# Expert weights in two gathers per tile, decay rows asked for earlier, 20 chunks of x1 read with the outputs

### What does this kernel compute?

```python
h   = rmsnorm(x, norm1_g) * (1.0 + scale1) + shift1
zg, z, xbc, dt_raw = split(h @ w_in + b_in)
y_a = gmlp_mixer(zg, ...)                # chunked spatial gating
y_b = ssd_mixer(z, xbc, dt_raw, ...)     # bidirectional chunked state space scan
x   = x + gate1 * (concat([y_a, y_b]) @ w_out)
h   = rmsnorm(x, norm2_g) * (1.0 + scale2) + shift2
x   = x + gate2 * hier_moe(h)            # 2 of 32 experts for each token
return rmsnorm(x, final_g)
# one expert: (silu(t @ w1[e]) * (t @ w3[e])) @ w2[e], w1 and w3 1024 x 256, w2 256 x 1024
```

### Which lines change?

The scratch of the expert weights becomes two tensors, and each tile's weights are gathered in two pieces. The piece of w1 and w3 (w13) waits for the first product (p_H) of the tile five before; the piece of w2 waits for its last product (p_Y). Weights of tiles 0 and 4 are asked for ahead of the list of token rows. SyncE issues the third and fourth quarter of the decay rows before the steps of the jobs. The combine's gather buffers yg move into the place of the expert weights, 20 instead of 16 buffers hold chunks of x1, and these are read at every fourth tile from tile 10 on, instead of every fifth. Semaphores are renamed to suit.

```diff
-    wc_d = dsc("wc_s", [32 * 128, 6144], BF16)
+    wc13_d = dsc("wc13_s", [32 * 128, 4096], BF16)
+    wc2_d = dsc("wc2_s", [32 * 128, 2048], BF16)
...
-    NG = 4
+    NG = 5
     xc = [Z.take("xc%d" % i, [128, D], F32) for i in range(4 * NG)]
-    yg = [Z.take("yg%d" % i, [128, 2, D], BF16) for i in range(4)]
+    yg = [nc.alloc_sbuf_tensor_at("yg%d" % i, [128, 2, D], BF16, offset=A.lo + 4096 * i) for i in range(4)]
...
+                if n >= 0 and i < LB:
+                    rrload(i + 1, 2)
+                if n >= 0 and i < LB and s < 3:
+                    rrload(i + 1, 3)
                 if s == 0 and (p - 1, 8) in STEPS:
                     after_job((p - 1, 8))
-                if n >= 0 and i < LB:
-                    rrload(i + 1, 2)
                 if (p, s) in STEPS:
                     after_job((p, s))
-                if n >= 0 and i < LB and s < 3:
-                    rrload(i + 1, 3)
...
-                e.wait_ge(*d_wt[j % NSTR].to(j // NSTR + 1))
+                e.wait_ge(*d_w13[j % NSTR].to(j // NSTR + 1))
...
+                e.wait_ge(*d_w2[j % NSTR].to(j // NSTR + 1))
...
-        for n in range(NTL):
-            if n == 1:
-                g.wait_ge(*v_li.to(4))
-                for i in range(2):
-                    g.wait_ge(d_h2[i], 16 * NCH // 2)
-                g.wait_ge(g_ms, 4)
-                rows(0)
-                rows(1)
-                rows(2)
-            if n >= 1:
-                rows(n + 2)
+
+        def w13(n):
+            if n < NTL:
+                t = t_no(n)
+                if n >= NSTR:
+                    g.wait_ge(*p_H.to(n - NSTR + 1))
+                g.indirect_dma_start(out=wt[n % NSTR][:, 0:4096], out_offset=None, in_=wc13_d[:, :], in_offset=IOA(ap=IDXW[:, t:t + 1], axis=0),
+                                     bounds_check=bW, oob_is_err=False).then_inc(d_w13[n % NSTR].sem, 16)
+
+        def w2(n):
             if n < NTL:
                 t = t_no(n)
                 if n >= NSTR:
                     g.wait_ge(*p_Y.to(n - NSTR + 1))
-                g.indirect_dma_start(out=wt[n % NSTR][:], out_offset=None, in_=wc_d[:, :], in_offset=IOA(ap=IDXW[:, t:t + 1], axis=0),
-                                     bounds_check=bW, oob_is_err=False).then_inc(d_wt[n % NSTR].sem, 16)
+                g.indirect_dma_start(out=wt[n % NSTR][:, 4096:6144], out_offset=None, in_=wc2_d[:, :], in_offset=IOA(ap=IDXW[:, t:t + 1], axis=0),
+                                     bounds_check=bW, oob_is_err=False).then_inc(d_w2[n % NSTR].sem, 16)
+        for n in (0, NSTR - 1):
+            w13(n)
+            w2(n)
+        g.wait_ge(*v_li.to(4))
+        for i in range(2):
+            g.wait_ge(d_h2[i], 16 * NCH // 2)
+        g.wait_ge(g_ms, 4)
+        rows(0)
+        rows(1)
+        for n in (1, 2, 3):
+            w13(n)
+            w2(n)
+            if n < 3:
+                rows(n + 1)
+        for m in range(1, NTL - 3):
+            rows(m + 3)
+            w13(m + 4)
+            if m >= 3:
+                w2(m + 2)
+        w2(NTL - 1)
...
-            if j >= 10 and j % 5 == 0 and (j - 10) // 5 < 4 * NG:
-                xload((j - 10) // 5)
+            if j >= 10 and j % 4 == 2 and (j - 10) // 4 < 4 * NG:
+                xload((j - 10) // 4)
```

More of the change, by code:

```diff
@@ L946, in build_nc @@
         for h in range(2):
-            pieces.append((wc_d[n * 128:(n + 1) * 128, h * 2048:(h + 1) * 2048], w13p[n * 128:(n + 1) * 128, h * 2048:(h + 1) * 2048]))
-        pieces.append((wc_d[n * 128:(n + 1) * 128, 4096:6144], w2p[n * 128:(n + 1) * 128, :]))
+            pieces.append((wc13_d[n * 128:(n + 1) * 128, h * 2048:(h + 1) * 2048], w13p[n * 128:(n + 1) * 128, h * 2048:(h + 1) * 2048]))
+        pieces.append((wc2_d[n * 128:(n + 1) * 128, :], w2p[n * 128:(n + 1) * 128, :]))
     NPB = 28
@@ L1658, in build_nc @@
     d_hs = [Again(d_wx[0], 32, 16)] + [Again(i, 16, 16) for i in d_wx[1:]] + [Again(d_z, 128, 16)]
-    d_wt, d_yg = [Again(i, 0, 16) for i in sems("d_wt", NSTR)], [Again(i, 0, 16) for i in sems("d_yg", 4)]
-    d_xc = [Again(i, 8 * NCH, 16) for i in d_xs + d_B]
+    d_w13, d_w2 = [Again(i, 0, 16) for i in sems("d_w13", NSTR)], [Again(i, 0, 16) for i in sems("d_w2", NSTR)]
+    d_yg = [Again(d_w2[i].sem, 16 * (NTL // NSTR), 16) for i in range(4)]
+    NJ = [16 * ((len(JL) + 1 - i) // 2) for i in range(2)]
+    d_xc = [Again(i, 8 * NCH, 16) for i in d_xs + d_B] + [Again(d_jb[0], NJ[0], 16)]
     d_ys = [Again(i, 8 * NCH, 16) for i in d_y] + [Again(i, 32 * NT, 16) for i in d_C]
-    d_o = [Again(i, 32 * NT, 16) for i in d_hT] + [Again(i, 128, 16) for i in d_wo]
+    d_o = [Again(i, 32 * NT, 16) for i in d_hT] + [Again(i, 128, 16) for i in d_wo] + [Again(d_jb[1], NJ[1], 16)]
     d_g2, d_fg = Again(d_c, 96, 16), Again(d_c2, 96, 16)
```

### Where does the old version spend its time?

How to read it: one execution, slowest core, us unless ns; L and a number is a source line. 1 busy time by engine, 2 the same in 40 slices (tenths; PEclk the granted TensorE clock), 3 DMA queues, 4 the chain that set the end, 5 groups by cost and what they waited for, 6 DMA issues and landing times.

```text
span 2147.2 us, 35207 instructions; the slowest of 8 cores (2104.5 to 2147.2 us)
## 1 busy us (share of the span) xinstructions
PE 1576.3 (73%) x10244; PEld 824.1 (38%) x10244; DVE 1383.2 (64%) x2154; ACT 1029.6 (48%) x1673; POOL 418.0 (19%) x616
## 2 busy tenths in 40 slices
PE   0768979788875699998999999995158788798000
PEld 0434545444433344444444444442124344344000
DVE  4337778777856467778777777768624344344798
ACT  5357767766654355555465555552023233233221
POOL 0000000000001011121112111110144444454552
PEclk9798999999976799999999999997579899899655
DMA  8887887766689657756665676551187767666598
GB/s 236 188 156 189 218 223 208 182 165 179 155 209 195 183 145 167 162 141 144 157 168 138 155 164 155 128 123 60 54 283 242 245 232 256 226 214 201 181 313 308
DMA packets 189324, 399.97 MB, mean 186 GB/s; under 512 B 75473, under 2 KB 91857, under 8 KB 183651
## 3 DMA queue, kind: packets, MB, share of 16 engines
q1 hardware_dynamic: 142388, 250.44, 36.0%
q0 software_dynamic: 46752, 147.28, 32.2%
HBM read 452.26 MB, written 166.21 MB: 288 GB/s over the span
## 4 chain that ended last, share of the span: by engine, by line
PE 38%; DVE 19%; DMA 18%; issue 12%; SPq 4%; POOL 4%; ACT 4%; DVEq 1%; POOLq 0%; ACTq 0%
DMA wt<-wc_s,IDXW 10%; PE PS L1123 9%; PE PS L1217 8%; PE PS L1788 5%; PE PS L355 3%; DMA RR<-cs_s 2%; PE PS L1806 2%; PE PS L371 2%; SPq L1042 2%; DMA adab<-w_ada 2%; DMA jb<-w_ada 2%; DVE xc L1902 1%; DVE cyf L1438 1%; DVE xc L1914 1%; PE PS L1140 1%
## 5 line engine op out<-in xcount | busy, mean ns | idle before, releaser
L1123 PE MATMUL PS<-wz,hTc 128*128 128x512 bf16 x1536 | 364.8, 380 | 13.9 <-DVE rsw L1312 11.2
L1788 PE MATMUL PS<-wt,hsT 128*128 128x512 bf16 x760 | 200.5, 411 | 83.5 <-DMA wt<-wc_s,IDXW 83.5
L1123 PEld LDWEIGHTS PS<-wz,hTc 128*128 128x128 bf16 x1536 | 148.7, 98 | 191.0 <-issue 20.0
L355 PE MATMUL PS<-hT,winx 128*128 128x512 bf16 x768 | 193.2, 400 | 12.6 <-ACT pre L605 7.9
L1820 ACT ACTIVATE hsT<-PS 128x1024 bf16<-128x1024 bf16 x95 | 97.2, 1023 | 152.6 <-PE PS L1779 151.5
L1842 DVE TENSOR_TENSOR yst<-PS,gate_bc 128x1024 bf16<-128x1024 f32 x95 | 116.2, 1225 | 65.8 <-PE PS L1806 55.9
L1834 DVE COPY aT<-PS 128x256 bf16<-128x256 bf16 x95 | 27.7, 292 | 181.0 <-PE PS L1797 170.3
L1881 POOL DMA_INDIRECT wt<-wc_s,IDXW x95 | 95.0, 1000 | 221.8 <-PE PS L1779 165.7
L1788 PEld LDWEIGHTS PS<-wt,hsT 128*128 128x128 bf16 x760 | 73.5, 103 | 167.3 <-issue 108.4
L1533 POOL TENSOR_SCALAR RS<-ST 128x1 f32<-128x1 f32 x32 | 13.5, 423 | 635.7 <-ACT junk L1287 635.7
L387 PE MATMUL PS<-RR,gT 116*128 116x256 bf16 x512 | 92.7, 297 | 52.1 <-DMA RR<-cs_s 34.6
(11 more groups left out here) (301 smaller groups left out, 3402.6 us busy)
## 6 DMA issues: line engine op xcount, KB each, us to landing
wc_s<-w13p POOLq DMA_DIRECT2D x64, 512.0 KB, 9.5
ys_s<-yst SPq DMA_DIRECT2D x95, 256.0 KB
xin<-x SPq DMA_DIRECT2D x32, 512.0 KB, 7.4
jb<-w_ada SPq DMA_DIRECT2D x32, 512.0 KB, 4.8
y_s<-yt SPq DMA_DIRECT2D x32, 512.0 KB
wc_s<-w2p POOLq DMA_DIRECT2D x32, 512.0 KB, 8.4
yv<-y_s SPq DMA_DIRECT2D x32, 512.0 KB, 12.0
xr<-x SPq DMA_DIRECT2D x32, 512.0 KB, 6.4
```

The source lines that it names most:

```text
L355: ins = e.matmul(bk(j % 2), lhsT=winx[:, k, j * 128:(j + 1) * 128], rhs=hT[p % 2][:, k, :], start=(k == 0), stop=(k == 7))
L1123: e.matmul(bk(b + n), lhsT=hTc[c % 3][:, k, :], rhs=wz[:, k, c0:c0 + 512], start=(k == 0), stop=False)
L1788: ins = e.matmul(bk(2 + j % 2), lhsT=hsT[j % 3][:, k, :], rhs=wt[j % NSTR][:, k * 512:(k + 1) * 512], start=(k == 0), stop=(k == 7))
```

### How fast was the old version?

| | us |
|---|---|
| median of 3 runs | 2165.61 (2152.7 to 2168.28) |
| the profiled execution's own time | 2148.76 |
| its span (slowest core; the others from 2104.5) | 2147.2 |
| PE busy | 1576.3 |
| DVE busy | 1383.2 |
| ACT busy | 1029.6 |
| POOL (GpSimd) busy | 418.0 |
| L1788, tile x w1 and w3: busy / idle before it | 200.5 / 83.5, for wt<-wc_s,IDXW |
| L1881, POOL's gather of weights: busy / idle before it | 95.0 / 221.8 |
| L1864, POOL's gather of token rows: busy / idle before it | 94.7 / 54.4 |

### What did the forecast say?

GpSimd's issue was taken as the expert stage's new limit: 366 us plus some 30 us of fill, bursts and last tiles, against some 430 us. With 30 us less there and 5 us from decay rows, it predicted 2130 us, range 2098 to 2162.

### What happened to the run time?

New time over old: 1.0198, so slower.

The changed kernel takes 2233.74 us (median of 6 runs, 2200.79 to 2273.68) against 2162.62 us before (2152.7 to 2168.28); the ratio is 1.0198, with a 95% interval of 1.0155 to 1.0240: slower, by 1.6 to 2.4%.

The account below looks back on a forecast made before the run.

Parts of the forecast that it names:

- the larger piece, released some 10 us earlier: Expert stage: w1 and w3 weights go out some three tiles (10 us) sooner, removing most of TensorE's 83.5 us of waits.
- GpSimd's issue becomes the limit: Expert stage: three gathers make 3.9 us per tile, above TensorE's 3.24 us; about 281 gathers, 366 us; 30 us less expected.
- the price of the third gather: Expert stage, GpSimd: one gather occupies it for 1.00 us and the next starts 0.30 us later.
- preloading two tiles' weights: Start of expert stage: 3.1 MB land before the burst that starts at 1573.90 us, sparing it about 10 us.
- the decay rows' earlier request: Decay-row waits, 34.6 us over all chunks: only those of the two later quarters can fall, by 5 us.
- 20 chunks of x1 are worth nothing: Combine: the 20 x1 chunks gain nothing, since VectorE is the chain there.
- The way to the other side that was named: Expert stage: token rows queue behind GpSimd's waits for weight slots, 4.4 us per tile, time stays 2168 us; no separate chance.

### Why was the prediction wrong?

The main cause of the slowdown is the third gather that GpSimd issues per tile. With three, signals from TensorE to ScalarE, VectorE and GpSimd arrive late on the cores of one die, up to 9.6 us (end of a tile's transposes to the start of the copy that waits for them). In the profiled executions that die's expert stage grows from 422 to 500 us, while it shrinks on the other from 416 to 393, and in all six executions the slowest core is on the die that lost. What shows it: with one gather of weights per tile, and beside it a second one whose rows are skipped, so that next to nothing more moves, the kernel took 2234.19 us, 1.0327 of the one before (1.0252 to 1.0401); with as many completion signals and more packets from SyncE it took 2163.92 us (0.9969). With one gather and the rest of the change it took 2172.5 us against 2170.72. With two gathers and no earlier release it took 2265.24 us against the same 2170.72.

- **That the larger piece, released some 10 us earlier, takes away most of the 83.5 us that TensorE waited for weights: the wait went, most of the gain did not come.** No wait for weights is left on any core, and the weights are asked for some 6 us earlier (14.3 instead of 7.9 us ahead of their product, core 7). But on the undisturbed die the transposes wait for token rows instead: 56.5 us on core 7, which had waited 56.7 us for weights. In the new order of the gathers the token rows go out 7.4 us ahead of their transposes, before 14.4. With the early release kept and the third gather left out (w2 gathered for five tiles only, so a third fewer bytes) that wait was 20.3 us on core 0, and the kernel took 2097.86 us in the profiled execution (median of five 2126.35).
- **That GpSimd's issue becomes the limit, at 3.9 us per tile, and the stage 30 us shorter: near on one die, wrong on the other.** Gathers follow every 1.26 us on core 7, 3.8 us for three, a tile takes 4.04 us on its die, and the stage there is 23 us shorter. The step that failed is the price of the third gather: it was taken to be GpSimd's own time, 1.30 us, and no more. It also holds up TensorE's signals to its neighbours: on core 0 ScalarE waited 126 us (88.6 + 37.8) in waits that ended with a late signal, on core 7 none. That term wasn't in the sum. It made the stage 30 us longer on core 0, where the granted clock stayed, and 77 us longer in the mean of its die, a part of which goes with a lower clock on cores 2 and 3.
- **That preloading two tiles' weights spares about 10 us: about half of it shows.** From the first tile's product to the fifth's it took 16.9 us on the undisturbed die, before 21.9, and on the other 20.0, before 21.6. The share of the preload in this isn't parted from the rest by any run.
- **That the decay rows' earlier request is worth 5 us: not seen.** TensorE's wait for them was 36.5 us in the mean of the eight cores before (29.8 to 43.6) and 40.9 after (30.1 to 50.2). With the new order and one gather the time moved by a factor of 1.0012 (0.9978 to 1.0045), which shows neither a gain nor a loss and leaves room for about 5 us of gain. That 20 chunks of x1 are worth nothing agrees with the same run.
- **The way to the other side that was named, token rows queued behind waits for weight slots, 4.4 us per tile and no change in time, isn't what happened.** On the undisturbed die GpSimd's waits for weight slots came to 32 us at most on core 7, and the transposes did wait for rows, but a tile took 4.04 us and the stage is shorter. The loss came by the late signals, which the prediction didn't name: its one way to the other side ended at an unchanged time.

The Trainium skill, "Perfetto Trace Analysis", section "Per-engine timelines", says that the time in which a signal reaches the other engines lies outside the interval that the profile reports, and that TensorE's end is an estimate. The trace agrees: the 6.2 us between the end of a transpose at 1805.29 us and ScalarE's start at 1811.52 us show on no instruction, only as idle time of the engine that waits, while TensorE's next product had started at 1805.12 us.

Open: what holds the signals back, and why on one die of each chip.

### What carries over to other kernels?

Count the gathers that GpSimd issues per tile before a transfer is split, and weigh what the split releases earlier against one more of them: here a gather that moved next to nothing cost 3.3%. When a wait is removed, look at what the same engine waits for next: here 56.7 us for weights became 56.5 us for token rows. Where the time of the slowest core and its profile disagree with the sum, look at the dies apart, and in the waits at those that end with a signal from no instruction: they show engines that stand still though the work they wait for is done. What an earlier release is worth without one more issue stays open here, since the run that had it (2097.86 us) also moved a third fewer bytes of weights.

### What did the runs show of the hardware?

- With the change, TensorE's signal to ScalarE came 2 us or more late for 30 to 40 of the 95 tiles' transposes on each core of one die, and for none on the other die, with the same program; waits of VectorE and GpSimd for TensorE ended late there too (105.9 and 35.2 us on core 0), while the recorded signals of ScalarE and VectorE were on time. In the five profiles of the experiments the die that showed most of it stayed the same on each chip (the second on one, the first on the other); with two late gathers two cores of the other die showed 48 and 59 us as well. In the kernel before, too, core 3 showed 28 us of "remote" waits where die 1 showed none.
- The delays stand beside unbroken runs of gathers. With the skipped gather, 94 transposes on die 0 had a signal over 2 us late (copy's start less the transposes' end); the copy's start came at the median 1.41 us after GpSimd's last gather had ended, and for 59 of the 94 that gather was the sixth of a run with gaps under 0.7 us. A run alone isn't enough: on die 1 of the same execution runs went on for up to 72 gathers, without one late signal. This is counted from the trace and says what goes together; GpSimd, too, waits for TensorE's signals, so a run can also end because they are late. A kernel that breaks up the runs wasn't tried.
- Beside the late signals the third gather cost the undisturbed die time as well, where nothing was released earlier: 450 us of expert stage with the skipped gather, 417 us on the same die with SyncE's copies. With two late gathers of weights, on the other chip, it was 431 us on the undisturbed die, and 427 with one gather; what makes the difference isn't shown.
